# Feed-forward entry: block sums and low parts of the first pairs moved from GpSimd to VectorE

**Trace summary.** The page is one execution under the profiler, slowest core; times in us unless marked ns, Lnnn a source line. Parts: engine busy times, 40 slices in busy tenths (PEclk is TensorE's granted clock), DMA queues, the critical chain, the costliest instruction groups (busy, mean ns, idle before and its releaser), DMA issues. The chain is left out here.

```text
span 3346.3 us, 51277 instructions
## 1 busy us (share of the span) xinstructions
PE 3166.0 (95%) x20077; PEld 2922.7 (87%) x20077; DVE 2230.3 (67%) x3110; ACT 1449.4 (43%) x2665; POOL 985.3 (29%) x748
## 2 busy tenths in 40 slices
PE   6899999997989999999997999999898999999998
PEld 4788788886889999999997878787698999999998
DVE  5555566655166878777973566666518777877895
ACT  3344444444233333334553556665514333334453
POOL 1122222222346434420033122222136544442000
PEclk9999999998999999999999999999899999999999
DMA  6333344333222222239662111111332222225864
GB/s 237 106 102 110 106 124 117 98 103 137 95 70 66 79 73 66 73 106 326 201 189 69 42 31 33 29 30 38 120 114 71 66 73 72 73 73 167 283 202 159
DMA packets 287964, 362.09 MB, mean 108 GB/s; under 512 B 38836, under 2 KB 214061, under 8 KB 286573
## 3 DMA queue, kind: packets, MB, share of 16 engines
q1 hardware_dynamic: 268205, 294.06, 27.9%
q10 hardware_dynamic: 11664, 42.47, 3.9%
q0 software_dynamic: 7856, 22.29, 1.9%
HBM read 277.74 MB, written 67.37 MB: 103 GB/s over the span
## 5 line engine op out<-in xcount | busy, mean ns | idle before, releaser
L198 PE MATMUL psum<-Hh,wh 128*128 128x384 f32 x2048 | 706.8, 345 | 43.5 <-PEq L1018 12.5
L200 PE MATMUL psum<-Hl,wh 128*128 128x384 f32 x2048 | 692.6, 338 | 0.0
L199 PE MATMUL psum<-Hh,wl 128*128 128x384 f32 x2048 | 692.3, 338 | 0.0
L198 PEld LDWEIGHTS psum<-Hh,wh 128*128 128x128 f32 x2048 | 390.1, 190 | 58.6 <-issue 34.1
L1670 DVE SCALAR_TENSOR_TENSOR ff_c<-ff_u,par,ff_c 128x1153 f32<-128x1153 f32 x176 | 401.4, 2281 | 6.1
L199 PEld LDWEIGHTS psum<-Hh,wl 128*128 128x128 f32 x2048 | 390.3, 191 | 0.0
L200 PEld LDWEIGHTS psum<-Hl,wh 128*128 128x128 f32 x2048 | 389.6, 190 | 0.0
L1402 POOL TENSOR_TENSOR wl<-wr,wh 128x1024 fp32r<-128x1024 f32 x88 | 235.4, 2675 | 202.4 <-ACT wh L1201 202.4
L1402 POOL TENSOR_TENSOR ff_dl<-ff_dr,ff_dh 128x1024 fp32r<-128x1024 f32 x76 | 202.1, 2661 | 301.3 <-ACT ff_dh L1201 301.3
L2499 DVE TENSOR_REDUCE da_nb<-psum 128x1 f32<-128x1152 f32 x144 | 174.7, 1233 | 63.3 <-PE psum L2440 63.3
L3085 PE MATMUL psum<-ident,ga_e 128*128 128x128 f32 x1168 | 169.7, 286 | 22.8 <-ACT ga_e L2907 20.9
(11 more groups left out here) (342 smaller groups left out, 7615.9 us busy)
## 6 DMA issues: line engine op xcount, KB each, us to landing
wr<-w_up SPq DMA_DIRECT2D x88, 512.0 KB, 3.8
ff_dr<-w_down SPq DMA_DIRECT2D x130, 256.0 KB, 3.5
wr<-w_down SPq DMA_DIRECT2D x112, 256.0 KB, 3.6
act_save<-ff_c SPq DMA_DIRECT2D x44, 512.0 KB, 2.6
da_mw<-mod_w ACTq DMA_DIRECT2D x40, 512.0 KB, 3.9
wr<-mod_w ACTq DMA_DIRECT2D x40, 512.0 KB, 4.8
ff_c<-act_save SPq DMA_DIRECT2D x88, 192.0 KB, 3.8
wr<-w_qkv_diff SPq DMA_DIRECT2D x24, 512.0 KB, 18.3
```

The lines of the kernel that those rows point to most:

```text
L198: pe.matmul(out, w_hi, m_hi, start=start, stop=False)
L199: pe.matmul(out, w_lo, m_hi, start=False, stop=False)
L200: return pe.matmul(out, w_hi, m_lo, start=False, stop=stop)
```

**Starting point.**

| | before |
|---|---|
| time, median of 3 runs | 3349.37 us (3346.62 to 3353.62) |
| the profiled execution: time, span | 3348.12 us, 3346.3 us |
| TensorE busy | 3166.0 us (95%) |
| VectorE busy | 2230.3 us (67%) |
| ScalarE busy | 1449.4 us (43%) |
| GpSimd busy | 985.3 us (29%) |
| longest wait of TensorE at the entry, first layer, second layer | 5.4 us, 5.1 us |

**Computes.**

```python
def conv_ffn(h, w_up, conv_w, conv_b, w_down):
    u = h @ w_up
    s = u.shape[1]
    up = jnp.pad(u, ((0, 0), (1, 1), (0, 0)))
    u = up[:, :s] * conv_w[0] + up[:, 1:s + 1] * conv_w[1] + up[:, 2:s + 2] * conv_w[2] + conv_b
    g, val = jnp.split(u, 2, axis=-1)
    return (jax.nn.silu(g) * val) @ w_down

def layer(x, cond, l, rope, ctx_kv):
    ...
    x = x + g_a * o
    f = conv_ffn(modulate(x, norm_ffn[l], sh_f, sc_f), w_up[l], conv_w[l], conv_b[l], w_down[l])
    return x + g_f * f, k, v
```

**Patch.** GpSimd no longer forms `T3`, splits the weights of pairs 1 and 2 or makes low parts of the sums; its first work after the norm is the sums of weight blocks of pair 3. VectorE does all of that, in the order shown. ScalarE's high parts are put in the same order, and its `silu(1)` comes before the copy of pair 2's value. One semaphore (`t_vec`) counts all sums.

```diff
-            for name, steps in (("T1", 3), ("T2", 2)):
-                for step in range(steps):
...
+            def t_low(name, sem):
+                for k in range(4):
+                    dve.wait_ge(b.t_hi, T_HIGH_AT[name, k])
+                    hi, lo = token_form(name)
+                    dve.tensor_tensor(lo[:, k, :], t_part(name, k), hi[:, k, :].bitcast(F32), ALU.subtract).then_inc(sem, 1)
+
+            def form_low(p, name):
+                dve.wait_ge(b.w_hi, SPLIT_AT[p, name])
+                raw, hi, lo = form_block(name)
+                dve.tensor_tensor(lo, raw, hi.bitcast(F32), ALU.subtract).then_inc(b.w_lo, 1)
+
+            t_sums("T1", (0, 1))
+            form_low(1, "A1")
+            t_sums("T1", (2,))
+            t_sums("T2", (0, 1))
+            form_low(1, "A2")
+            dve.wait_ge(b.w_lo, wo_split(7))
+            t_sums("T3", (0, 1, 2))
             convs(0, 0)
             convs(0, 1)
             mult(0)
...
+            form_low(2, "A1")
+            for name in ("T1", "T2", "T3"):
+                t_low(name, b.t_lo)
+            t_sums("T4", (0, 1))
+            form_low(2, "A2")
+            t_low("T4", b.t4_lo)
```

GpSimd and ScalarE:

```diff
-            pool.wait_ge(b.w_lo, wo_split(7))
-            pool.wait_ge(b.hi_d, 2 * KC)
-            pool.wait_ge(b.lo_d, 2 * KC)
-            for step in range(3):
-                for k in range(4):
-                    t_sum(pool, b.t_pool, "T3", k, step)
-            form_lo(1, "A1")
-            t_low("T3", (0, 1))
-            form_lo(1, "A2")
-            t_low("T1", range(4))
-            form_lo(2, "A1")
-            t_low("T3", (2, 3))
-            t_low("T2", range(4))
-            if CLASSIC == 3:
-                form_lo(2, "A2")
+            pool.wait_ge(b.w_lo, SPLIT_AT[CLASSIC - 1, "A2"])
             pool.wait_ge(b.t_lo, T_LOW_AT["T3", 3])
             form_sums(pool, CLASSIC)
...
             classic_out(0, 0)
             form_hi(1, "A1")
+            classic_out(0, 1)
+            form_hi(1, "A2")
+            t_high("T1")
             act.wait_ge(b.saved, 16 * NN)
             act.wait_ge(b.xr_d, KC * NN)
-            t_high("T3", (0, 1))
-            classic_out(0, 1)
-            form_hi(1, "A2")
-            t_high("T1", range(4))
-            t_high("T3", (2, 3))
-            t_high("T2", range(4))
+            t_high("T2")
+            t_high("T3")
             silu(0)
...
+            classic_out(1, 0)
+            form_hi(2, "A1")
+            classic_out(1, 1)
+            form_hi(2, "A2")
+            t_high("T4")
+            classic_out(2, 0)
             for name in ("A1", "S12", "S34"):
-                form_hi(CLASSIC, name)
...
+                form_hi(3, name)
+            silu(1)
+            classic_out(2, 1)
```

More of the change, by code:

```diff
@@ L738 @@
 SPLITS = len(SPLIT_AT)
-T_HIGH = [("T3", 0), ("T3", 1)] + [("T1", k) for k in range(4)] + [("T3", 2), ("T3", 3)] + [("T2", k) for k in range(4)] \
-    + [("T4", k) for k in range(4)]
+T_HIGH = [(name, k) for name in ("T1", "T2", "T3", "T4") for k in range(4)]
 T_HIGH_AT = counted(T_HIGH)
 T_LOW_AT = counted(T_HIGH[:12])
-T_STEP0 = {"T1": 0, "T2": 12, "T4": 20, "T3": 0}
+T_STEP0 = {"T1": 0, "T2": 12, "T3": 20, "T4": 32}
+T_STEPS = {"T1": 3, "T2": 2, "T3": 3, "T4": 2}
 def down_name(q):
@@ L799, in phase_trunk @@
         "x_in0 x_in1 pads w_in0 w_in1 w_hi w_lo wo_mm added mm copied summed joined conv silu prod st0 st1"
-        " sq_d acc_d stat ms_d r_d bc xr_d hi_d lo_d saved t_vec t_pool t_hi t_lo t4_lo"
+        " sq_d acc_d stat ms_d r_d bc xr_d hi_d lo_d saved t_vec t_hi t_lo t4_lo"
         " dw0 dw1 dw2 dw3 dw4 dw5 dw6 dw7 aw0 aw1 aw2 aw3 dn_hi dn_lo dn_sum dk dn_add rows0 rows1"
@@ L895, in t_part, with t_sum @@
         return spots["T1" if name == "T4" else name][k]
-    def t_sum(eng, sem, name, k, step):
+    def t_sum(eng, name, k, step):
         hi = lambda i, cols: g.Hh[:, i, cols].bitcast(F32)
@@ L903, in t_sum @@
         if step:
-            eng.wait_ge(sem, T_STEP0[name] + 4 * (step - 1) + k + 1)
+            eng.wait_ge(b.t_vec, T_STEP0[name] + 4 * (step - 1) + k + 1)
         first, second, op = {
@@ L909, in t_sum @@
             "T4": [(hi(k + 4, N0), t_part("T2", k), ALU.subtract), (out, lo(k + 4, N0), ALU.add)]}[name][step]
-        eng.tensor_tensor(out, first, second, op).then_inc(sem, 1)
+        eng.tensor_tensor(out, first, second, op).then_inc(b.t_vec, 1)
     def form_sums(eng, p):
@@ L1244, in silu, with t_high @@
                 act.activation(c_slot(p, 0), c_slot(p, 0), ACT.Silu).then_inc(b.silu, 1)
[L1246 to L1251, removed]
+            def t_high(name):
+                for k in range(4):
+                    act.wait_ge(b.t_vec, T_STEP0[name] + 4 * (T_STEPS[name] - 1) + k + 1)
                     act.activation(token_form(name)[0][:, k, :], t_part(name, k), ACT.Copy).then_inc(b.t_hi, 1)
@@ L1305, in _ @@
             form_hi(1, "A1")
+            classic_out(0, 1)
+            form_hi(1, "A2")
+            t_high("T1")
             act.wait_ge(b.saved, 16 * NN)
             act.wait_ge(b.xr_d, KC * NN)
-            t_high("T3", (0, 1))
-            classic_out(0, 1)
-            form_hi(1, "A2")
-            t_high("T1", range(4))
-            t_high("T3", (2, 3))
-            t_high("T2", range(4))
-            silu(0)
[L1315 to L1323, removed]
-            for name in ("A1", "S12", "S34"):
-                form_hi(CLASSIC, name)
[L1326 to L1330, removed]
+            t_high("T2")
+            t_high("T3")
+            silu(0)
+            classic_out(1, 0)
[4 more added lines that the diff above has]
+            classic_out(2, 0)
+            for name in ("A1", "S12", "S34"):
+                form_hi(3, name)
+            silu(1)
+            classic_out(2, 1)
             for p in range(CLASSIC, FC):
@@ L1402, in form_lo @@
                 pool.tensor_tensor(lo, raw, hi.bitcast(F32), ALU.subtract).then_inc(b.w_lo, 1)
[L1404 to L1408, removed]
             out_lo(2)
@@ L1423, in _ @@
             nf.root(pool, 2)
-            pool.wait_ge(b.w_lo, wo_split(7))
-            pool.wait_ge(b.hi_d, 2 * KC)
-            pool.wait_ge(b.lo_d, 2 * KC)
-            for step in range(3):
-                for k in range(4):
-                    t_sum(pool, b.t_pool, "T3", k, step)
-            form_lo(1, "A1")
-            t_low("T3", (0, 1))
-            form_lo(1, "A2")
-            t_low("T1", range(4))
-            form_lo(2, "A1")
-            t_low("T3", (2, 3))
-            t_low("T2", range(4))
-            if CLASSIC == 3:
-                form_lo(2, "A2")
+            pool.wait_ge(b.w_lo, SPLIT_AT[CLASSIC - 1, "A2"])
             pool.wait_ge(b.t_lo, T_LOW_AT["T3", 3])
             form_sums(pool, CLASSIC)
-            for name in ("A1", "S12", "S34")[CLASSIC == 2:]:
+            for name in ("A1", "S12", "S34"):
                 form_lo(CLASSIC, name)
@@ L1781, in _, with t_sums @@
             dve.wait_ge(b.lo_d, 2 * KC)
-            for name, steps in (("T1", 3), ("T2", 2)):
-                for step in range(steps):
+            def t_sums(name, steps):
+                for step in steps:
                     for k in range(4):
-                        if name == "T2" and step == 0:
-                            dve.wait_ge(b.t_vec, 8 + k + 1)
-                        t_sum(dve, b.t_vec, name, k, step)
+                        if step == 0 and name == "T2":
+                            dve.wait_ge(b.t_vec, T_STEP0["T1"] + 8 + k + 1)
+                        if step == 0 and name == "T4":
+                            dve.wait_ge(b.t_lo, T_LOW_AT["T1", k])
+                            dve.wait_ge(b.t_vec, T_STEP0["T2"] + 4 + k + 1)
+                        t_sum(dve, name, k, step)
+            def t_low(name, sem):
+                for k in range(4):
+                    dve.wait_ge(b.t_hi, T_HIGH_AT[name, k])
[12 more added lines that the diff above has]
+            t_sums("T3", (0, 1, 2))
             convs(0, 0)
```

**After the run.** Faster: a run takes 0.74% less time than it did.

| | before | after |
|---|---|---|
| time, median | 3351.17 us (3346.62 to 3353.62, 4 runs) | 3326.35 us (3321.43 to 3328.68, 4 runs) |
| ratio | | 0.9926, 95% interval 0.9914 to 0.9938 |
| span of the profiled execution | 3346.3 us | 3323.7 us |
| TensorE busy | 3166.0 us | 3159.7 us |
| VectorE busy | 2230.3 us | 2247.2 us |

What follows compares the result with a forecast made beforehand. TensorE was taken to bound the kernel, starving at each feed-forward layer's entry. About 12 us saved per layer, 24 in both, less one or two for leftovers, took 3351.17 us to 3326 us, between 3318 and 3336.

Steps and rivals of the forecast that it cites:

- The norm's step: At each feed-forward entry, with GpSimd cleared, some five norm steps save 0.75 us each; normed columns end nearly 4 us sooner.
- The split's step: Pair 1's gate split, moved to VectorE, takes about 1.25 us; TensorE waits about half a microsecond instead of 5.4 us.
- The clock's step: At the feed-forward entry, TensorE's granted clock, brought to 0.83 by half clock after each pause, should hold.
- The sum: Pair 1 starts sooner and at full clock: about 12 us per layer, 24 in both, less one or two for leftovers.
- The other side: VectorE's queue delays pair 2's gate split, TensorE pauses and its clock falls; all gain is lost, ending near 3357 us.

**Why the prediction was right.**

**The main cause.** At the entry of each feed-forward layer GpSimd and VectorE held each other up on work that TensorE was waiting for: GpSimd's low part of pair 1's gate weights (the split) took 7.83 us beside VectorE's sums and kept TensorE waiting 5.4 us, and beside GpSimd's T3 sums a pair of instructions of VectorE's norm, its normalising of the last token block, took 1.48 us instead of 0.74. Two of the moved pieces carry all of the gain that these runs can tell. With only the T3 sums put back on GpSimd the kernel took 3335.61 us, with only the split put back 3342.44 us, and with both 3352.0 us, against 3326.35 us for the change and 3349.97 us before. The losses of 9.3 us and 16.1 us add up to 25.4 us, and both together lost 25.6 us; each is uncertain by some 5 to 6 us. With both put back, the rest of the change left the time at 1.0002 of before (0.9992 to 1.0011), so it is worth less than 4 us either way.

The two effects are not wholly apart. From the norm's first instruction to ScalarE's copy of pair 1's finished value, the traces of the two layers together are longer than in the changed kernel by 9.8 us with the T3 sums back, by 18.5 us with the split back, and by 25.9 us with both, about 2.5 us less than the two apart: where the norm is late as well, TensorE waits for the split 5.4 us and not 6.5.

**It is the overlap, not the engine.** With the gate split on GpSimd and VectorE held still meanwhile, the split took 2.76 us and the kernel 3326.7 us; with VectorE's sums running beside it the split took 8.35 us and the kernel 3342.44 us. The first of the two is as good as moving the split to VectorE, where it took 1.22 us, as far as the medians tell; in the trace each layer's stretch from the norm's first instruction to the copy of pair 1's value is 1.1 us longer. The split did not run slowly beside the sums: it hardly ran at all until they were over. It ended 2.2 us after VectorE's last sum before the change (1001.59 and 1003.81 us), with the split alone put back (997.52 and 999.72 us) and with VectorE held still (988.68 and 990.92 us), and with VectorE idle, later in the kernel before, the same instruction takes 2.40 us.

**The norm's step.** The prediction said that a pair of norm instructions would fall from 1.48 to 0.74 us once GpSimd was idle, and that the normed columns would end nearly 4 us sooner. They did: from the first norm instruction of the last token block (976.03 us before, 978.56 after) to the end of its last (at 992.22 and 990.61) it took 16.2 us before and 12.1 us after, 4.1 us less. In the profiled execution after the change the norm began 2.5 us later, which is why its times lie later than the forecast's 988.5 us for the normed columns and 993.5 us for the start of pair 1: counted from the norm's start they came 0.4 and 0.5 us sooner than forecast.

**The split's step.** The prediction took the 7.83 us of the split on GpSimd as its time beside VectorE's token sums. Beside them it stood, as said above; in its last 2.2 us the first step of VectorE's convolution began, and that took 2.92 us where it takes 0.87 us with GpSimd idle. The split took 1.22 us on VectorE where 1.25 us was estimated from the token sums. Half a microsecond of wait was expected at the start of pair 1, and there was none: the split ended at 995.49 us and TensorE's matmuls went on at 995.54 us, 0.19 us after the one before. That was without a margin.

**The clock's step.** Before, the granted clock fell to 0.50 twice in the entry, each time after TensorE had stood or stuttered: 3 matmuls in 2 us at the norm, then none for 5.4 us before pair 1. At 0.50, the lower of the two levels (1.2 GHz), the first 15 matmuls of pair 1 took 4.87 us; at the pitch of 0.173 us that they have at 1.00 they would have taken 2.6 us. After the change the clock stayed at 1.00, as forecast, and it held too through the single pause of 0.95 us when the split was on GpSimd with VectorE held still.

**The sum.** From the norm's first instruction to TensorE's start on pair 1 the trace shows 27.8 us before (976.03 to 1003.86) and 17.0 us after (978.56 to 995.54): 10.8 us, and 2.3 us more from the clock in pair 1, 13.1 us for the first layer. In the second, from the norm's first instruction to ScalarE's copy of pair 1's finished value, it shows 55.6 and 42.3 us: 13.3 us. The prediction had about 12 us per layer and took off one or two in all for leftovers that it did not work out; the medians differ by 24.8 us for two layers. So the steps were right and the sum a little low, and that 3326 us was met within 1 us is luck: the four runs of the changed kernel alone lie between 3321.43 and 3328.68 us.

**The other side.** The fear was that pair 2's gate split, queued on VectorE behind the convolutions and the product of pair 0, would keep TensorE waiting. It ended at 1017.81 us, and TensorE began pair 2 at 1020.61 us, 2.8 us later; about 2 us had been counted. No wait for it shows in either layer. The price put on this case, 3357 us, was not worked out from rows, and no run tests it.

**Who held up whom.** Beside GpSimd's T3 sums the norm instruction with two SBUF inputs (`Hl` from `ff_c` and `Hh`) doubled from 0.74 to 1.49 us a pair, and the one that takes its other input from PSUM stayed at 0.74 us. The Trainium skill, page "SBUF — State Buffer", section "Who interferes with whom", says that a VectorE instruction with two inputs in SBUF contends with a GpSimd instruction that reads SBUF, and that one with at most one such input does not, unless it runs in a 2-port performance mode. These two norm instructions agree with it. Whether the convolution's first step, which was held up beside the split (2.92 us for 0.87 us), ran in such a mode no run here shows.

Of the split and the sums, one side stood: the split ended 2.2 us after VectorE's last sum, and the convolution's step behind them ended 0.6 us after the split. The Trainium skill, page "SBUF — State Buffer", section "SBUF: two separate sides", says that whichever starts first gets the shared ports for its whole instruction and that the other fully blocks. The traces agree with the full block. What the rule does not tell is that a run of VectorE's sums without a gap kept the split out from one sum to the next: the split's record begins 5.6 us before the last sum ended in the kernel before, and every sum still went ahead of it.

**What to carry to other kernels.**

When an instruction on GpSimd takes several times its usual length, look at what VectorE does in the same microseconds before blaming the engine or the queue in front of it; here 2.76 us became 8.35 us by overlap alone, and what set the length was when VectorE's run of sums ended. Where TensorE waits for one small piece, either put it on the engine that finishes it soonest or keep the other engine still for that moment: the medians of the two, 3326.35 and 3326.7 us, cannot be told apart here. And price a pause of TensorE with the slow matmuls that follow it: the 5.4 us wait was followed by another 2.3 us lost at half clock.

**What the runs showed of the hardware that was not expected.**

The same two instructions can hold each other up either way round. In the kernel before, VectorE makes the four low parts of T4 while GpSimd splits the gate weights of pair 2, in both layers:

```profile
1021.10 4.77 POOL L1402 TENSOR_TENSOR wl<-wr,wh 128x1024 fp32r<-128x1024 f32 x1 [3.07 <-ACT wh L1201]
1021.65 1.95 DVE L1800 TENSOR_TENSOR tf<-ff_c,tf 128x384 fp32r<-128x384 f32 x4
...
2590.89 2.56 POOL L1402 TENSOR_TENSOR wl<-wr,wh 128x1024 fp32r<-128x1024 f32 x1 [3.39 <-ACT wh L1201]
2591.25 6.34 DVE L1800 TENSOR_TENSOR tf<-ff_c,tf 128x384 fp32r<-128x384 f32 x4
```

In the first layer VectorE's low parts followed its sums without a gap and took 1.95 us, as with GpSimd idle, and the split took 4.77 us, ending 2.3 us after them. In the second there were 0.06 us between VectorE's last sum, which ended at 2591.19 us, and its low parts; the split took 2.56 us, and the low parts 6.34 us, beside the split and GpSimd's own low parts behind it. So the operation alone does not settle which engine yields. That the gap did is a reading of these two layers, and no run tests it.
